# Tile 1's layer-0 expert rows: half of the key rows and all of the value rows served one stage later

## The chip, the cores and the metric

One core of a Trainium2 chip. The metric is the time of one execution in microseconds, as the device reports it; the kernel before was run three times.

## What is computed

One inference step of a two-layer trunk: layer 0 is an RWKV-7 time mixer, layer 1 a GLA mixer, each followed by a product-key expert mixer (PEER). 256 prompt tokens are two tiles of 128 rows (tile 0 and tile 1); 8 decode sequences of 4 tokens are the third tile, "the sample". All arithmetic is float32, D = 1024.

```python
def _peer(h, wq, subkeys, u, v):          # per token
    q = (xt @ wq).reshape(..., 8, 2, 128); s = einsum(q, subkeys)
    s1, i1 = top_k(s[:, :, 0], 16);  s2, i2 = top_k(s[:, :, 1], 16)
    sc, pos = top_k(s1[..., :, None] + s2[..., None, :], 16)
    expert = i1[pos // 16] * 128 + i2[pos % 16];  gate = softmax(sc)
    act = gelu(einsum('thed,td->the', take(u, expert), xt))   # key rows
    return einsum('the,thed->td', gate * act, take(v, expert)) # value rows
# per layer: x = x + gt1 * mix(norm(x));  x = x + gt2 * _peer(norm(x))
```

Each token asks for 8 x 16 = 128 experts, so a tile of 128 tokens gathers 128 "rows" of u and 128 of v, where one row is 128 partitions x 4 KB; the sample, spread over the partitions by four copies, needs 32 of each.

## The kernel before, in words

Everything is one program with hand-written queues for the five engines, tied by semaphores. The order of stages is the same in each queue: ... `core(SAMPLE)`, `out(0, SAMPLE)`, `gla_mixer((0,))`, `out(1, (0,))`, `gla_mixer((1, SAMPLE))`, ... Here `core(t)` is the RWKV mixer of a tile (for the sample in two halves `hh`, each with five attention products, a solve, four state updates, four state stores), `out(li, (t,))` is the output projection, the norm, the query projection in four blocks of weights (2 MB each) and the choice of experts, and `gla_mixer` is the GLA mixer (projections through seven blocks of weights, then `gla` with seven levels that go from engine to engine).

Expert rows are side work inside these stages. GpSimd (`gather`, L720) issues one indirect DMA per row, strictly in the order u(0,0), v(0,0), u(0,1), v(0,1), u(0,S), v(0,S), u(1,0), ... into a ring of eight slots (two groups of four). A slot is filled again only when its row was used (`rows_used`).

- Key rows are used by VectorE, one `tensor_tensor_reduce` each (`row_product`, L1126). `open_rows(li, t, first, count, rate, paired)` opens a stretch of them; each `fill()` (a PSUM tile taken by VectorE) and each `scalar_done()` then serves `rate` of them through `serve` (with `paired`, `fill` alone). `weights_due` serves what is left, multiplies by the gates (`weigh`, after ScalarE's gelu) and builds the diagonals for TensorE (`build`).
- Value rows are used by TensorE in rounds of four rows, eight matmuls a round (`value_round`), which sum into the PSUM bank `total`. `open_values(li, t, rate)` opens them; each `operands()`, `for_vector()` and `for_scalar()` serves `rate` rounds, `rounds_now(n)` does n at once, `rest_values()` the remainder with five clock-raising products after each. A round waits for its four gathers. `add_experts` on VectorE waits for the last round, adds `total` into x and frees it.
- `raise_clock(n)` is n products of constants into a PSUM bank that is not read.

Weights come through two buffers of 2 MB (`wring`), issued by SyncE in order; a load waits for the release of its buffer. Vectors (gates, scales, shifts) come through three slots `vring`, and the order of `mod_vec` on SyncE has to match the order in which VectorE takes them.

In the kernel before, the sample's mixer serves all 128 key rows of tile 1: rows 0 to 63 in half 0 and 64 to 127 in half 1, at rate 4.0, each half closed by `weights_due(0, 1, hh)`. The value rows of tile 1 open at the end of that mixer, go through `out(0, SAMPLE)` (five forced rounds) and `gla_mixer((0,))`, which ends with `rest_values()` and `add_experts(0, 1)`. The sample's 32 key rows are served at rate 7 in `out(1, (0,))`.

## Time and profile before

| | |
|---|---|
| median of 3 runs | 2939.84 us (2929.86 to 2946.71) |
| the profiled execution | 2938.69 us, span 2936.6 us |
| mean granted TensorE clock | 0.802 |
| busy of the span | PE 66%, DVE 54%, ACT 10%, POOL 45% |
| DMA | 840.72 MB, mean 286 GB/s |

The engines' names in the rows: PE is TensorE, PEld its weight loads, DVE VectorE, ACT ScalarE, POOL GpSimd, SPq the SyncE queue. The page shows where the time goes by group; the stretch in question was read from the engines' rows in order of time, since nearly all matmuls have one line (L1939) and only their operands tell them apart: `psum<-arena 128*32` is a value round (16 records), `psum<-pick,ident` is `raise_clock`, `psum<-hT,wring` a query or GLA projection.

### The profile page before, as it was taken

What the parts mean: (1) busy time and instruction counts of PE and PEld (TensorE: products, weight loads), DVE (VectorE), ACT (ScalarE), POOL (GpSimd) and SP (SyncE); (2) the same over time, 40 slices, a digit from 0 to 9 for tenths busy, and PEclk for the clock granted to TensorE, in tenths of its full rate; (3) what the DMA queues carried; (4) which work ended last, traced back from release to release, by engine and by line L of the source; (5) the groups of instructions that cost most, each with busy time, mean ns of one, the idle gap of its engine ahead of it and who ended that gap; (6) DMA issues with size and microseconds to landing.
All of it is one profiled execution on the core that took longest, in us unless ns stands there. A gap on an engine that the chain in (4) does not pass through costs nothing.

```text
span 2936.6 us, 26684 instructions
## 1 busy us (share of the span) xinstructions
PE 1934.3 (66%) x10129; PEld 1224.6 (42%) x10129; DVE 1594.2 (54%) x2987; ACT 280.3 (10%) x442; POOL 1315.3 (45%) x1160
## 2 busy tenths in 40 slices
PE   6889857938868776567667758678247864453533
PEld 2379613427836335354245227363125433350100
DVE  5253386574933646768312147875961738766033
ACT  1111000111100010000100110001100000000000
POOL 0000013442643655656334235556754675467774
PEclk8889979967879887677789879789578986676876
DMA  7520687963789896767998869789888998899997
GB/s 262 206 97 1 212 301 254 327 230 121 250 277 330 306 339 212 254 208 250 341 343 331 308 241 335 265 301 398 292 280 342 407 386 296 277 355 385 409 410 311
DMA packets 303193, 840.72 MB, mean 286 GB/s; under 512 B 46030, under 2 KB 57214, under 8 KB 303068
## 3 DMA queue, kind: packets, MB, share of 16 engines
q0 software_dynamic: 165888, 604.05, 56.5%
q1 hardware_dynamic: 126612, 230.60, 22.2%
q10 hardware_dynamic: 10568, 4.38, 0.6%
q8 instruction: 81, 1.33, 0.2%
q14 instruction: 44, 0.36, 0.0%
HBM read 828.63 MB, written 10.31 MB: 286 GB/s over the span
## 4 chain that ended last, share of the span: by engine, by line
PE 31%; DVE 25%; DMA 21%; POOL 11%; issue 7%; ACT 3%; PEld 1%; SPq 0%; ACTq 0%; DVEq 0%; PEldq 0%; POOLq 0%
PE psum L1939 29%; DVE arena L1126 9%; POOL arena L720 8%; DVE arena L1106 7%; DMA arena<-in_peer_v,idx_v 7%; POOL wring L720 2%; DMA wring<-in_peer_wq 2%; DMA wring<-in_ada_w 2%; DMA wring<-in_gla_w_in 2%; DMA wring<-in_rw_w_rkv 2%; DMA out<-arena 1%; DVE hT L1106 1%; PE psum L1957 1%; DMA hc<-in_peer_v,idx_v 1%; DMA wring<-in_peer_v,idx_u 1%
## 5 line engine op out<-in xcount | busy, mean ns | idle before, releaser
L720 POOL DMA_INDIRECT arena<-in_peer_u,idx_u x560 | 730.3, 1304 | 1058.8 <-DVE acts L1126 498.8
L1939 PE MATMUL psum<-arena 128*32 128x512 f32 (+6 forms) x3662 | 622.0, 569 | 436.9 <-DMA arena<-in_peer_v,idx_v 170.9
L1126 DVE CUSTOM_DVE_ANT_0 arena<-arena,hc 128x1024 f32<-128x1024 f32 x544 | 644.3, 1224 | 83.6 <-DMA arena<-in_peer_u,idx_u 57.1
L720 POOL DMA_INDIRECT arena<-in_peer_v,idx_v x428 | 424.2, 991 | 463.4 <-PE psum L1939 341.4
L1939 PEld LDWEIGHTS psum<-arena 128*32 128x32 f32 (+2 forms) x3662 | 325.0, 171 | 659.5 <-issue 467.1
L1939 PE MATMUL psum<-pick,ident 128*128 128x256 f32 x1038 | 263.5, 409 | 47.2 <-DVEq L1385 37.7
L1939 PE MATMUL psum<-wring,arena 128*32 128x512 f32 (+3 forms) x728 | 216.3, 677 | 79.4 <-DMA wring<-in_peer_v,idx_v 42.4
L1939 PEld LDWEIGHTS psum<-pick,ident 128*128 128x128 f32 x1038 | 206.3, 204 | 134.9 <-issue 57.0
L1939 PE MATMUL psum<-hT,wring 128*128 128x128 f32 (+3 forms) x1824 | 238.0, 293 | 23.3 <-DMA wring<-in_peer_wq 13.6
L1939 PEld LDWEIGHTS psum<-hT,wring 128*128 128x128 f32 (+1 forms) x1824 | 225.8, 198 | 46.3 <-issue 21.3
L1939 PE MATMUL psum<-wring,hT 128*128 128x512 f32 (+1 forms) x480 | 192.4, 560 | 14.5 <-DMA wring<-in_gla_w_in 10.9
L766 ACT ACTIVATE arena<-psum 128x512 f32<-128x512 f32 (+6 forms) x125 | 97.3, 779 | 878.2 <-PE psum L1939 640.5
L1939 PEld LDWEIGHTS psum<-wring,arena 128*128 128x128 f32 (+2 forms) x728 | 87.1, 174 | 205.3 <-issue 188.8
L1939 PEld LDWEIGHTS psum<-wring,hT 128*128 128x128 f32 x480 | 89.5, 205 | 117.0 <-issue 98.8
L1106 DVE TENSOR_TENSOR arena<-arena 128x1024 f32<-128x1024 f32 (+4 forms) x148 | 124.7, 843 | 16.0 <-ACTq L1008 5.5
L1939 PE MATMUL psum<-wring,cT 128*32 128x512 f32 x384 | 68.3, 853 | 64.4 <-DMA wring<-in_ada_w 45.8
L1126 DVE CUSTOM_DVE_ANT_0 arena<-arena,psum 128x1024 f32<-128x1024 f32 x16 | 19.5, 1221 | 139.9 <-DMA arena<-in_peer_u,idx_u 139.2
L1246 DVE MAX8 arena<-psum 128x8 f32<-128x128 f32 x64 | 19.1, 299 | 135.1 <-PE psum L1939 132.7
L1106 DVE TENSOR_TENSOR arena<-psum,vring 128x1024 f32<-128x1024 f32 x12 | 14.7, 1224 | 140.3 <-PE psum L1939 95.6
L1957 PE MATMUL psum<-ident,arena 128*128 128x128 f32 x148 | 29.5, 367 | 80.5 <-DVEq L1642 42.6
L720 POOL DMA_INDIRECT wring<-in_peer_v,idx_v x64 | 61.3, 957 | 20.1 <-issue 18.6
L1112 DVE SCALAR_TENSOR_TENSOR arena<-arena,muT,hT 128x128 f32<-128x128 f32 (+1 forms) x96 | 40.2, 418 | 51.9 <-PEq L2042 48.1
(234 smaller groups left out, 1785.8 us busy)
## 6 DMA issues: line engine op xcount, KB each, us to landing
wring<-in_ada_w SPq DMA_DIRECT2D x24, 2048.0 KB
wring<-in_peer_wq SPq DMA_DIRECT2D x24, 2048.0 KB
wring<-in_rw_w_rkv SPq DMA_DIRECT2D x12, 2048.0 KB
wring<-in_gla_w_in SPq DMA_DIRECT2D x12, 2048.0 KB
wring<-in_rw_wo SPq DMA_DIRECT2D x6, 2048.0 KB
wring<-in_gla_wo SPq DMA_DIRECT2D x6, 2048.0 KB
vring<-mod_d SPq DMA_DIRECT2D x20, 512.0 KB
arena<-in_peer_u,idx_u POOLq DMA_INDIRECT x560, 6.2
```

The costliest lines, as they stand in the source:

```text
L720: pool.indirect_dma_start(slot(s, n), None, v_rows if side else u_rows, bass.IndirectOffsetOnAxis(index, 0)).then_inc(rows_landed[s], 16)
L766: done(act.activation(dst, shaped(fill(cols)[0:rows, :], dst), func, scale=scale), scalar_drained)
L1106: done(dve.tensor_tensor(out, i0, i1, op), s)
L1112: done(dve.scalar_tensor_tensor(out=out, in0=i0, scalar=sc, in1=i1, op0=o0, op1=o1), s)
L1126: dve.tensor_tensor_reduce(slot(s, n), slot(s, n), hidden(li, t), 1.0, 0.0, MUL, ADD, acts[:, (3 * li + t) % 2, col:col + 1]).then_inc(row ...
L1246: done(dve.max(vals[:, 0:8], src))
L1939: return nc.tensor.matmul(out, lhsT, rhs, start=start, stop=stop)
L1957: last = nc.tensor.transpose(ps[:, k * P:(k + 1) * P], src[:, k * P:(k + 1) * P], ident[:])
```

## The change

The number of rows, products and rounds is the same. What moves:

- `core(SAMPLE)`: key rows 0 to 63 of tile 1 run at rate 2.0 over both halves and are closed by `weights_due(0, 1, 0)` in half 1; half 0 has no `weights_due`.
- `out(0, SAMPLE)`: VectorE opens rows 64 to 127 after the norms, at 16 per `fill()`, then rests, weighs and builds. TensorE serves no value round there, fans out the second half's weights after the query blocks, and opens v(0, 1) at rate 0.5.
- `gla_mixer((0,))`: no rest and no `add_experts` at its end.
- `out(1, (0,))`: TensorE makes four rounds after the output projection, one more in each query block, then rests; VectorE adds v(0, 1) after the first two query blocks and then serves all 32 key rows of the sample in one go.
- SyncE: `mod_vec(0, 5)` is issued after the query weights.

```diff
 # SyncE
             vec(row("gla_gnorm"))
-            mod_vec(0, 5)
             out_weights(a["gla_wo"][0])
             gla_out(0)
+            mod_vec(0, 5)
 # ScalarE, core / out
-                    weights_due(0, 1, hh)
+                    if hh:
+                        weights_due(0, 1, 0)
-                if li:
-                    weights_due(*((0, SAMPLE, 0), (1, 0, 1), (1, 1, 1))[t])
+                if li or t == SAMPLE:
+                    weights_due(*((0, SAMPLE, 0), (1, 0, 1), (li, 1, 1))[t])
 # VectorE
-            RATES = {"mix": 14, "core1": 1.9, "core2": 4.0, "enter": 6, "gla": 2.6, "out": 7}
+            RATES = {"mix": 14, "core1": 1.9, "core2": 2.0, "query": 16, "enter": 6, "gla": 2.6, "out": 7}
 # core
-                    weights_due(0, 1, hh)
-                    if hh == 0:
-                        open_rows(0, 1, 64, 64, RATES["core2"])
+                    if hh:
+                        weights_due(0, 1, 0)
 # gla_mixer
-                else:
-                    add_experts(0, 1, add_tmp)
 # out
-                if li and t == 0:
-                    open_rows(0, SAMPLE, 0, SHORT, RATES["out"])
                 if li == 0 and t == SAMPLE:
                     adaln((0,))
+                    open_rows(0, 1, 64, 64, RATES["query"], True)
-                    if li and t < SAMPLE and half == 0:
-                        weights_due(*((0, SAMPLE), (1, 0, 1))[t])
+                    if li and t == 0 and half == 0:
+                        add_experts(0, 1, add_tmp)
+                        open_rows(0, SAMPLE, 0, SHORT, 0)
+                        weights_due(0, SAMPLE)
+                    if li and t == 1 and half == 0:
+                        weights_due(1, 0, 1)
                 if t == SAMPLE:
-                    if li:
-                        rest_rows()
-                        weigh(1, 1, 1)
+                    rest_rows()
+                    weigh(li, 1, 1)
                     ...
+                    build(li, 1, 1)
                     choose(li, SAMPLE, 0, PH // COPIES)
-                    if li:
-                        build(1, 1, 1)
 # TensorE, core / gla_mixer / out
-                    fan_weights(0, 1, hh)
-                if sample:
-                    open_values(0, 1, VALUE_RATES["out"])
+                    if hh:
+                        fan_weights(0, 1, 0)
-                else:
-                    rest_values()
-                if tiles[0]:
-                    rounds_now(4 if li else 1)
+                rounds_now({(0, 1): 1, (1, 0): 4, (1, 1): 4}.get((li, tiles[0]), 0))
-                        rounds_now({(0, SAMPLE): 1, (1, 1): 2}.get((li, tiles[0]), 0))
+                        rounds_now({(1, 0): 1, (1, 1): 2}.get((li, tiles[0]), 0))
+                if li == 0 and tiles[0] == SAMPLE:
+                    fan_weights(0, 1, 1)
+                    open_values(0, 1, VALUE_RATES["out"])
                 if li and tiles[0] == 0:
+                    rest_values()
                     open_values(0, SAMPLE, 0)
```

## Rows read from the trace of the kernel before

**Rows 1.** The page, part 3: gathers' queue: packets, MB, share of 16 engines
```profile
q0 software_dynamic: 165888, 604.05, 56.5%
```

**Rows 2.** Stretches: length, busy (instructions) per engine, granted clock, DMA share, GB/s
```profile
1095.00:1404.00 309.00, 196.75 (x876) 147.17 (x876) 222.96 (x323) 24.00 (x35) 174.90 (x127) 0.70 0.73 236
1404.00:1474.00 70.00, 48.83 (x204) 17.53 (x208) 19.64 (x20) 5.74 (x10) 16.77 (x16) 0.82 0.94 333
1474.00:1574.00 100.00, 72.94 (x536) 50.14 (x536) 12.12 (x17) 5.61 (x10) 42.82 (x45) 0.86 0.93 347
1574.00:1750.00 176.00, 110.83 (x569) 53.39 (x566) 58.07 (x125) 22.82 (x42) 65.60 (x68) 0.84 0.82 294
1750.00:1906.00 156.00, 116.25 (x648) 82.70 (x648) 116.10 (x307) 12.69 (x23) 75.62 (x64) 0.85 0.84 297
2700.00:2850.00 150.00, 72.26 (x428) 16.25 (x420) 12.51 (x21) 0.00 (x0) 112.29 (x120) 0.80 1.03 405
```

**Rows 3.** DVE in order of time, mixer half 0: two attention tiles
```profile
1099.15 1.23 DVE L1106 TENSOR_TENSOR arena<-psum,lt 128x1024 f32<-128x1024 f32 x1 [5.31 <-PE psum L1939]
1105.00 1.22 DVE L1106 TENSOR_TENSOR arena<-psum,low 128x1024 f32<-128x1024 f32 x1
```

**Rows 4.** Groups by line, DVE, 1095 to 1255: count, busy us, mean ns, idle
```profile
L1126 DVE CUSTOM_DVE_ANT_0 arena<-arena,hc 128x1024 f32<-128x1024 f32 x60 | 70.2, 1226 | 1.6 <-DVE arena L1106 0.7 <-DVE arena L1477 0.4 <-DVE hT L1106 0.4
```

**Rows 5.** PE in order of time, mixer half 0, around the clock-raising products
```profile
1115.74 7.14 PE L1939 MATMUL psum<-pick,ident 128*128 128x256 f32 x32
1129.13 3.78 PE L1939 MATMUL psum<-arena 128*128 128x128 f32 x16 [6.25 <-DVEq L1468]
...
1182.90 4.58 PE L1939 MATMUL psum<-pick,ident 128*128 128x256 f32 x10
1187.27 3.74 PE L1939 MATMUL psum<-arena 128*128 128x512 f32 x8
```

**Rows 6.** ACT in order of time: third state copy of each half
```profile
1239.83 1.02 ACT L766 ACTIVATE arena<-psum 64x1024 f32<-64x1024 f32 x1 [13.16 <-DMA out<-arena]
...
1398.19 1.02 ACT L766 ACTIVATE arena<-psum 64x1024 f32<-64x1024 f32 x1 [3.52 <-DMA out<-arena]
```

**Rows 7.** PE in order of time, sample's mixer end to first queries
```profile
1439.41 3.64 PE L1939 MATMUL psum<-wring,cT 128*32 128x512 f32 x16 [7.73 <-DMA wring<-in_ada_w]
...
1458.20 15.18 PE L1939 MATMUL psum<-wring,hT 128*128 128x512 f32 x32
...
1500.83 9.36 PE L1939 MATMUL psum<-hT,wring 128*128 128x128 f32 x64 [5.53 <-DMA wring<-in_peer_wq]
```

**Rows 8.** PE in order of time, GLA levels: first round of two pairs
```profile
1700.35 4.29 PE L1939 MATMUL psum<-arena 128*32 128x512 f32 x24 [5.22 <-DMA arena<-in_peer_v,idx_v]
...
1713.98 4.29 PE L1939 MATMUL psum<-arena 128*32 128x512 f32 x24 [5.56 <-DMA arena<-in_peer_v,idx_v]
```

**Rows 9.** PE, out(1, (0,)): clock-raising products, first query block
```profile
1769.67 15.78 PE L1939 MATMUL psum<-pick,ident 128*128 128x256 f32 x72 [0.30 <-PE psum L1939]
...
1794.35 9.38 PE L1939 MATMUL psum<-hT,wring 128*128 128x128 f32 x64 [1.27 <-ACT arena L766]
```

**Rows 10.** DVE: adaln((0,)) ends; a product that waited; the sample's diagonals
```profile
1498.37 1.22 DVE L1106 TENSOR_TENSOR hc<-hc,vring 128x1024 f32<-128x1024 f32 x1
...
1796.84 1.23 DVE L1126 CUSTOM_DVE_ANT_0 arena<-arena,hc 128x1024 f32<-128x1024 f32 x1 [0.81 <-DMA arena<-in_peer_u,idx_u]
...
1842.08 1.23 DVE L1106 TENSOR_TENSOR arena<-rep,acts 128x1024 f32<-128x1024 f32 x1
```

**Rows 11.** POOL: one gather; gathers by stretch, ns min/median/max, first and last start
```profile
1368.69 1.99 POOL L720 DMA_INDIRECT arena<-in_peer_u,idx_u  x1 [0.31 <-issue]
...
L720 POOL DMA_INDIRECT arena<-in_peer_u,idx_u x126: 933/954/1995, 1085.2 to 1388.7; - x126
DMA to landing us min/median/max: 4.9/5.7/8.0
...
L720 POOL DMA_INDIRECT arena<-in_peer_u,idx_u x17: 933/977/1987, 2637.4 to 2659.9; - x17
```

## The prediction

> **What bounds the kernel now.** I read the stretches first [rows 2]: they give each stage's length, engine load and transfer rate. The sample's mixer (1095 to 1404) is the one with room in the transfers, 236 GB/s, while VectorE is busy 223 of 309 us. From 1404 to 1906 the rates are 333, 347, 294 and 297 GB/s; a stretch in which only rows are gathered reaches 405. So the change takes side work out of the stage where VectorE is the limit and puts it where transfers nearly are. Then I read the engines in order of time. In the mixer VectorE goes from one attention tile to the next in 5.85 us [rows 3]: 1.22 for the tile and four products, each a step of 1.15 (the busy mean is 1.226 [rows 4], neighbours overlap by 0.08). Last I looked at how fast a value round can come: during the levels of tile 0's GLA mixer the same wait on gathers comes back after 13.6 us [rows 8], and two rounds lie in it. That is 2 x 2.1 MB in 13.6 us, 308 GB/s, less than 405: a group of four slots is issued, lands and is used before it is filled again. One row is 604.05 MB / 1152 = 0.524 MB [rows 1]; a round is four of them, at best 6.8 us.
>
> The whole sum below is made against the profiled execution, 2938.7 us (span 2936.6 and 2.1 around it), 1.1 us under the median.
>
> **1. The sample's mixer: -49 us.** Rate 4.0 to 2.0 over 28 services in two halves: 56 of the 112 served products go; the last 8 are left in either kernel. Which were on the path? (a) Attention, per half: 8 products between five tiles, TensorE needs 3.8 us a batch [rows 5], VectorE 1.22 + 2 x 1.15 = 3.5 afterwards, so nearly all is gained: 8 x 1.15 = 9.2 us. The 16 `raise_clock` products behind (7.1 us [rows 5]) still end before VectorE does. (b) Products served while the states are loaded or TensorE computes are hidden today: nothing. (c) From the reduced states to the last update, 14 products go per half, 16 us, but TensorE takes their place twice: its batch and five clock-raising products end only just ahead of 1187.3, and the update after it takes 3.7 [rows 5], so VectorE waits till 1190.9 where today it is ready at 1192.4. I get 9.2 us. Both halves: 2 x 18.4 = 37. (d) Half 0 also loses its 8 rest products, gelu and deal. The third state copy waited 13.2 us for a store in half 0 and 3.5 in half 1 [rows 6]; without gathers behind it I take half 1's figure, 9 less, and 3 for gelu and deal: 12. Bounds: -30 (TensorE replaces more, the store stays slow) to -85 (all 64 products, 73, and 12).
>
> **2. End of that mixer to the end of the output projection: -9.5.** No value round runs and no gather is on the queues. The loads of `ada_w` and `rw_wo` gate TensorE here: one wait is 7.7 us [rows 7]. I take 5 off it, 1.9 for the round before the turn and 2.5 for the second output weight. Bounds -15 to 0.
>
> **3. Norms and queries of the sample: +27.5.** Today TensorE ends the projection at 1473.4 and begins tile 0's GLA mixer at 1574 (100.7 us). Afterwards `adaln((0,))` ends some 18 us behind the projection (today 26, 1499.6 [rows 10]; the rounds between and their waits go). From there VectorE owes 64 products, and TensorE can't go on, because the fan-out of the weights waits for the last. Eight rows lie in the ring; 56 are to come, 29.4 MB, beside four loads of weights, 8.4 MB. At 375 GB/s, midway between 347 and 405 [rows 2], 37.8 MB take 101 us from about +20; the last product, copy, gelu, weighing and fan-out add 7: +128 against 100.7. The wait for the first query weight (5.5 us today [rows 7]) is gone, but that is cover, not gain: the products are what is late now. Bounds: VectorE alone, 18 + 64 x 1.15 + 9 = 101, so 0; every row at 2.04 us, the product that waited 0.81 for its gather [rows 10], 18 + 2 + 114 + 9: +42.
>
> Beside u gathers GpSimd's call takes 933 ns at least, 954 in the median, 1995 at most [rows 11]. The Trainium skill ("SBUF — State Buffer", section "SBUF: two separate sides") states that descriptors of GpSimd's DMAs are not written while VectorE holds the shared port pair, and that the other side then blocks for the whole operation; that speaks against bursts of sixteen products. The median says that it isn't the usual case here. By the rule, applied to every call, this term would be 1.995 + 0.31 us a row, 129 us for 56 rows, 27 more than I take.
>
> **4. Tile 0's GLA mixer: +4.** It has 38 services of half a round, 19 rounds; today 16 are left when it begins. The three more come at the end: one after the levels, one between the two last products, one before the last turn. By slots and the 6.8 us of a round the last ends 8 us later. The q and k blocks lose some 4 of their waits, since their weights have landed. `add_experts` leaves the end; the output projection, which ends where the clock-raising products start, at 1769.4 [rows 9], hides it today, so nothing. Bounds -4 to +20 (three full rounds).
>
> **5. Tile 0's output and query stage: +80.** From the projection's end, P. Today: the diagonals of the sample stand at 1843.3 [rows 10], P + 74. Afterwards: two of the four forced rounds find their rows there, the other two need a pair's period and a share lost to the query weights: P + 21. Then the 15.8 us of `raise_clock(36)` [rows 9], which today run while VectorE norms, come on top: P + 37. Turns, keys and two rounds: first query block at P + 49 (today 1794.35, P + 25). Seven rounds are left, at 7.8 us each (6.8 and what two weight loads take): P + 103. Only then can `add_experts(0, 1)` run, 2.6, and the gathers of the sample's rows follow the last value rows through the same slots. Eight are used by P + 116; the other 24 go at 1.41 us, the step of the 17 calls from 2637.4 to 2659.9 [rows 11]: P + 150, and 4 for gelu and build. P + 154, +80. What follows (the rest of the choice, the sample's eight value rounds under it, the next mixer) stands as it did relative to that point. The moved `mod_vec` is issued well before P + 103 and costs nothing; were it late it would be one 0.5 MB load, under 8 us. Bounds: +55 (transfers at 405 GB/s throughout) to +100 (P at a full pair late, row step of 2.04).
>
> **Sum.** -49 - 9.5 + 27.5 + 4 + 80 = +53: 2938.7 + 53 = 2991.7, say 2991. A check by bytes: 1404 to 1906 moves 156 MB in 502 us, 311 GB/s [rows 2]. With 64 rows more, 33.6 MB, it is 189.6 MB; my sum makes it 604 us, 314 GB/s. It is as if the region kept its rate.
>
> **The rivals.** *There is room* (10%). The moved rows ride in the idle part of the transfers, and 1404 to 1906 keeps its length; only the mixer's gain is left: 2938.7 - 49 = 2890, faster. Its place is the two query stages, its point of decision the mean rate: 189.6 MB in 502 us is 378 GB/s, and it breaks even with today at 551 us, 344 GB/s. For it: 405 is reached where rows alone move. Against it: there the ring has twice the groups, here rounds wait 5.2 and 5.6 us a pair [rows 8], and the stretch before the key rows reopen has no gather at all.
>
> The Trainium skill ("DMA: Bandwidth & Descriptors", section "Where 436 GB/s comes from") gives about 358 GB/s as what a core gets from HBM and says that this side binds; the trace disagrees, 405 over 150 us [rows 2]. By its figure this rival would end at 189.6 / 358 = 530 us and 2918.
>
> *The ring doesn't bind* (14%). The region runs at 336 GB/s, about what the query stage reaches today with both kinds of traffic (347 [rows 2]): 564 us, +62 - 49 = +13: 2952, no change that can be measured.
>
> *Gathers locked out in the bursts* (8%). Each call beside a product takes the longest of [rows 11], 2.3 us with the gap: 27 more in term 3 and 24 x 0.9 = 21 in term 5: 3039.
>
> *The mixer gains little* (6%): TensorE, at a granted clock of 0.70 there [rows 2], becomes the limit in every service: -30 instead of -49: 3010.
>
> **How the numbers follow.** The forecast has 62%, with its own range 2960 to 3025 from terms 1, 3 and 5. For 8 in 10 the range reaches down to the ring rival and up nearly to the locked one: 2942 to 3035. A measurement of this kernel can tell about 0.5%, 15 us, from no change: faster 0.11 (room, and a little of the lower tail), same 0.13, slower 0.76.
>
> **What the profile after would show.** Attention tiles 3.6 to 3.8 us apart in the mixer and its end near 1355; GpSimd without gathers from there to the norms; 64 products in four bursts, TensorE waiting before tile 0's GLA mixer near 1592 - 49 = 1543; the levels at 13.6 us a pair as now; in out(1, (0,)) the 72 clock-raising records behind four rounds, and 32 products in one run that waits for gathers, some 80 us later against P. I would be wrong if the pair's period fell under 10 us, if the bursts ran at 1.15 us a product, or if the stages after that took up the delay.

## The result, and the profile after

The kernel before took 2942.85 us (median of 4, 2929.86 to 2946.71), the changed one 2996.95 us (median of 4, 2993.64 to 2999.52): ratio 1.020, 95% interval 1.0168 to 1.0233, so slower by 54 us. The profiled execution of the changed kernel took 2996.5 us, the forecast was 2991. The sum of the forecast was right within 6 us, in part by luck: two of its five terms were too small by 11 and 14 us, on opposite sides.

The page of the changed kernel: its span, the engines' busy time, and the gathers' DMA queue (packets, MB, share of 16 engines). The same 604.05 MB are gathered [rows 1], over 57.5 us more.

```profile
span 2994.1 us, 26688 instructions
PE 1934.6 (65%) x10129; PEld 1221.0 (41%) x10129; DVE 1599.9 (53%) x2987; ACT 281.6 (9%) x443; POOL 1311.5 (44%) x1160
...
q0 software_dynamic: 165888, 604.05, 54.9%
```

The stretches of the changed kernel, columns as in [rows 2], cut at the same events of the program: the sample's mixer, its output projection, its norms and queries, tile 0's GLA mixer, tile 0's output and query stage.

```profile
1095.00:1344.00 249.00, 178.66 (x875) 135.30 (x873) 148.92 (x197) 23.30 (x30) 83.85 (x64) 0.79 0.52 163
1344.00:1406.00 62.00, 44.35 (x136) 16.72 (x136) 19.07 (x19) 5.67 (x9) 0.00 (x0) 0.76 0.69 243
1406.00:1537.00 131.00, 55.47 (x353) 51.10 (x352) 93.75 (x160) 8.02 (x16) 90.61 (x64) 0.68 0.93 347
1537.00:1731.00 194.00, 135.52 (x654) 63.34 (x654) 56.85 (x113) 24.08 (x44) 74.88 (x77) 0.84 0.82 294
1731.00:1898.00 167.00, 84.88 (x593) 56.16 (x592) 62.48 (x140) 8.11 (x11) 84.74 (x83) 0.77 0.87 313
```

The mixer fell from 309 to 249 us: VectorE is busy 149 of them instead of 223, the granted clock is 0.79 instead of 0.70, and the transfers run at 163 GB/s. The last three stretches moved at 347, 294 and 313 GB/s. [Rows 2] has 347, 294 and 297 in stretches that end elsewhere. Cut at the events of the last two, the kernel before has

```profile
1574.00:1769.00 195.00, 128.56 (x609) 61.76 (x606) 67.48 (x140) 23.84 (x43) 70.44 (x71) 0.83 0.79 282
1769.40:1842.10 72.70, 55.68 (x384) 51.88 (x384) 50.19 (x126) 7.39 (x11) 37.07 (x29) 0.89 0.94 338
```

Tile 0's GLA mixer takes in 2 MB more in the same time. In the other two stages the moved rows got no faster transfers; they got time.

TensorE in half 1 of the mixer, in order of time: the batch of the last attention tile, clock-raising products, the next batch, an update's batch, a state transpose, the fan-out of the weights that closes the mixer.

```profile
1237.33 2.05 PE L1938 MATMUL psum<-arena 128*128 128x128 f32 x16 [1.50 <-DVE hc L1107]
1239.22 7.07 PE L1938 MATMUL psum<-pick,ident 128*128 128x256 f32 x32
1249.52 2.05 PE L1938 MATMUL psum<-arena 128*128 128x128 f32 x16 [3.23 <-DVEq L1469]
...
1303.19 3.60 PE L1938 MATMUL psum<-arena 128*128 128x512 f32 x8
...
1328.14 1.92 PE L2265 MATMUL psum<-ident,arena 128*64 128x128 f32 x8 [5.60 <-DVEq L1504]
...
1344.26 1.12 PE L1938 MATMUL psum<-acts,pick 128*128 128x64 f32 x4 [4.96 <-DVEq L1286]
```

The same events in the kernel before:

```profile
1280.10 7.07 PE L1939 MATMUL psum<-pick,ident 128*128 128x256 f32 x32
1295.20 3.78 PE L1939 MATMUL psum<-arena 128*128 128x128 f32 x16 [8.03 <-DVEq L1468]
...
1355.14 3.60 PE L1939 MATMUL psum<-arena 128*128 128x512 f32 x8
...
1404.48 0.91 PE L1939 MATMUL psum<-acts,pick 128*128 128x64 f32 x3 [3.31 <-DVEq L1285]
```

The mixer ends 60 us earlier (1404.5 to 1344.3). The difference stands at 5 us when half 0's clock-raising products start, 41 at half 1's (1280.1 to 1239.2), 46 at the batch behind, 52 at the update's batch, 60 at the end.

The two places where it is given back. First TensorE before tile 0's GLA mixer, and GpSimd's gathers between 1406 and 1530 (the form of [rows 11]):

```profile
1534.03 1.97 PE L1938 MATMUL psum<-acts,pick 128*128 128x64 f32 x8 [47.25 <-DVEq L1286]
1537.27 3.78 PE L1938 MATMUL psum<-hT,wring 128*128 128x128 f32 x16 [1.28 <-ACT wf L800]
```

```profile
L720 POOL DMA_INDIRECT arena<-in_peer_u,idx_u x56: 933/1666/1993, 1427.2 to 1524.9; - x56
...
DMA to landing us min/median/max: 5.8/8.4/11.6
```

TensorE stands still for 47 us until VectorE has made and weighed the 64 sums. The second block says that the 56 calls took 933, 1666 and 1993 ns (least, median, most). The mixer's end to the first product of the GLA mixer was 1404.5 to 1574 and is 1344.3 to 1537.3.

Then out(1, (0,)), TensorE in order of time: the first two forced rounds, the third, the fourth, the 72 clock-raising products, the first query block, the last value rounds. The gap in brackets is the wait before the row.

```profile
1731.70 3.64 PE L1938 MATMUL psum<-arena 128*32 128x512 f32 x32 [0.56 <-PE psum L1938]
1747.75 3.64 PE L1938 MATMUL psum<-arena 128*32 128x512 f32 x16 [12.41 <-DMA arena<-in_peer_v,idx_v]
1755.87 3.64 PE L1938 MATMUL psum<-arena 128*32 128x512 f32 x16 [4.47 <-DMA arena<-in_peer_v,idx_v]
1759.44 15.89 PE L1938 MATMUL psum<-pick,ident 128*128 128x256 f32 x72
...
1790.65 7.41 PE L1938 MATMUL psum<-hT,wring 128*128 128x128 f32 x64
...
1834.71 4.69 PE L1938 MATMUL psum<-arena 128*32 128x512 f32 x24 [7.31 <-DMA arena<-in_peer_v,idx_v]
1839.24 7.31 PE L1938 MATMUL psum<-hT,wring 128*128 128x128 f32 x64
1846.48 1.92 PE L1938 MATMUL psum<-arena 128*32 128x512 f32 x16
```

And VectorE behind them: the addition of the value sums, the sample's first and last key products, its diagonals.

```profile
1848.64 1.22 DVE L1107 TENSOR_TENSOR arena<-psum,vring 128x1024 f32<-128x1024 f32 x1 [1.80 <-PEq L1870]
...
1851.37 1.22 DVE L1127 CUSTOM_DVE_ANT_0 arena<-arena,hc 128x1024 f32<-128x1024 f32 x1
...
1894.12 1.23 DVE L1127 CUSTOM_DVE_ANT_0 arena<-arena,hc 128x1024 f32<-128x1024 f32 x1 [0.41 <-DMA arena<-in_peer_u,idx_u]
...
1897.26 1.22 DVE L1107 TENSOR_TENSOR arena<-rep,acts 128x1024 f32<-128x1024 f32 x1
```

The diagonals stand at 1897.3 instead of 1842.1: 55 us late. The span is 57.5 us longer, so the stages behind them neither take up nor add more than 2 us.

### The profile page after: what moved, and what is told of

Same layout as the page of the kernel before. It is cut to its first block, busy times and chain, and to the rows that moved or that the text cites. A ratio compares the mean times of both kernels' runs of the same rounds, so it can differ in the third digit from the quotient of the medians.

```text
span 2994.1 us, 26688 instructions
## 1 busy us (share of the span) xinstructions
PE 1934.6 (65%) x10129; PEld 1221.0 (41%) x10129; DVE 1599.9 (53%) x2987; ACT 281.6 (9%) x443; POOL 1311.5 (44%) x1160
## 3 DMA queue, kind: packets, MB, share of 16 engines
q0 software_dynamic: 165888, 604.05, 54.9%
## 4 chain that ended last, share of the span: by engine, by line
PE 34%; DVE 21%; DMA 19%; POOL 14%; issue 7%; ACT 3%; PEld 1%; SPq 0%; ACTq 0%; DVEq 0%; POOLq 0%; PEldq 0%
PE psum L1938 32%; POOL arena L720 12%; DMA arena<-in_peer_v,idx_v 7%; DVE arena L1107 6%; DVE arena L1127 6%; POOL wring L720 2%; DMA wring<-in_gla_w_in 2%; DMA wring<-in_ada_w 2%; DMA wring<-in_rw_w_rkv 2%; DMA hc<-in_peer_v,idx_v 1%; DMA wring<-in_peer_wq 1%; DVE hT L1107 1%; ACT arena L766 1%; DMA wring<-in_peer_v,idx_u 1%; PE psum L1956 1%
## 5 line engine op out<-in xcount | busy, mean ns | idle before, releaser
L1938 PE MATMUL psum<-arena 128*32 128x512 f32 (+7 forms) x3662 | 616.6, 569 | 468.9 <-DMA arena<-in_peer_v,idx_v 172.9
L1938 PEld LDWEIGHTS psum<-arena 128*32 128x32 f32 (+2 forms) x3662 | 318.1, 169 | 695.0 <-issue 520.3
L1938 PE MATMUL psum<-wring,hT 128*128 128x512 f32 (+1 forms) x480 | 194.2, 563 | 17.8 <-DMA wring<-in_gla_w_in 12.4
L1938 PE MATMUL psum<-acts,pick 128*128 128x64 f32 x64 | 13.1, 371 | 114.3 <-DVEq L1286 114.3
L1107 DVE TENSOR_TENSOR arena<-arena,psum 128x512 f32<-128x512 f32 (+2 forms) x45 | 35.1, 780 | 72.5 <-PE psum L1938 71.3
```

Source lines behind the costliest of these rows:

```text
L1107: done(dve.tensor_tensor(out, i0, i1, op), s)
L1938: return nc.tensor.matmul(out, lhsT, rhs, start=start, stop=stop)
```

## The experiments

Each group of experiments ran on one chip with its own runs of the kernel before (medians 2928.17, 2930.45 and 2933.27 us for the three groups), so ratios are compared across groups and times within one. The verdicts rest also on three stretches of each kernel's one profile, in us: the mixer's end, from there to "the fan-out" (TensorE's first use of the weights of tile 1's rows 64 to 127), and from there to "the diagonals" of the sample.

| kernel | mixer's end | to the fan-out | to the diagonals |
|---|---|---|---|
| changed | 1344.3 | 189.8 | 363.2 |
| changed, again | 1340.2 | 187.1 | 359.7 |
| rate 4.0 | 1353.7 | 188.6 | 368.6 |
| no clock-raising | 1350.3 | 188.0 | 345.7 |
| rows early | 1342.5 | 172.0 | 358.6 |
| choosing first | 1340.9 | 189.1 | 382.2 |
| last part undone | 1338.7 | 185.5 | 352.0 |
| half value rows | 1335.4 | 187.0 | 328.9 |
| half key rows | 1342.4 | 188.3 | 355.2 |
| narrow products | 1344.0 | 182.5 | 360.3 |
| two repairs | 1340.4 | 181.4 | 351.5 |
| two repairs, last part undone | 1346.2 | 183.7 | 356.6 |

One profile is one execution. Kernels that have a stretch in common differ in it by this much: the mixer's end 1335.4 to 1350.3 (eleven at rate 2.0; the kernel before has 1404.5, and 1395.7 without clock-raising products in a later stage), to the fan-out 185.5 to 189.8 (seven), to the diagonals 355.2 to 368.6 (six). A difference is read as an effect only where it lies outside.

**The clock-raising products.** First group.

```diff
-                raise_clock(36 if li and tiles[0] == 0 else 12)
+                raise_clock(0 if li and tiles[0] == 0 else 12)
```

> The kernel after without the 36 clock-raising products between the four forced rounds and the turns of out(1, (0,)). Theory (they lie on the path now, 15.8 us, but give the ring time to fill: the nine rounds behind them are then bound by the ring at 6.8 us and more): the first of the nine comes some 14 us earlier, the last some 8 to 12 earlier: 2985 to 2989. Rival (the clock falls and takes it back: query blocks at the lower granted clock, 4 x 7 us more): 2997 to 3010. Rival (ring alone binds all thirteen rounds, nothing is gained): 2997.

Measured: 2985.69 us, ratio 1.0206 (1.0175 to 1.0237). The time is as expected, but the ratio is not under the changed kernel's (1.020 and 1.021), so no gain in the whole time is shown. The stretch from the fan-out to the diagonals is 345.7 us instead of 359.7 and 363.2, 14 to 18 less, where 8 to 12 were expected; that is 10 less than the shortest of the six. This profile's mixer ended 6 us late, without any edit there. The same edit in the kernel before, third group:

> The kernel before without its 72 clock-raising products in out(1, (0,)). Theory (there they run while VectorE norms, so they are covered, and they lie bare only in the changed kernel, where they come behind four forced rounds): within 0.3% of the kernel before, between 0.997 and 1.004. Rival (they cost their 16 us in both kernels): 0.995.

Measured: 2935.88 against 2933.27 us, ratio 1.0008 (0.9984 to 1.0031), as expected. TensorE in order of time in that kernel, first transpose and first query block after the projection:

```profile
1771.90 1.94 PE L1957 MATMUL psum<-ident,hc 128*128 128x128 f32 x8 [16.70 <-DVEq L1236]
...
1781.40 10.33 PE L1939 MATMUL psum<-hT,wring 128*128 128x128 f32 x64 [1.27 <-ACT arena L766]
```

Where the products were, TensorE now waits 16.7 us for VectorE. In the kernel before they are covered; in the changed one they lie bare in a stage whose order is otherwise set by gathers. The same 72 instructions changed their price because four forced rounds were put ahead of them.

**The rate in the mixer.** First group: `"core2": 2.0` to `4.0`.

> The kernel after with the mixer's rate at 4.0 again: rows 0 to 63 are all served in half 0, none in half 1. The total number of products in the mixer is that of the kernel after. Theory (VectorE sets the pace where products lie between its tiles, 22 of 28 services on the path, TensorE takes over below some 3.8 us a tile): half 0 loses the 18 us that rate 2.0 gave it, half 1 gains less than that, since below two products a tile TensorE's 3.8 us and its clock-raising products bind: some 5 us. So about 13 us slower than the kernel after, 3010. Rival (each product on the path costs its 1.15 us wherever it lies): no change, 2997. Rival (TensorE binds already, and the gain in the mixer came from the missing gelu and store wait alone): no change either, but then half 0 must be as long as in the kernel after, and here the attention tiles must be 3.7 us apart in spite of four products.

Measured: 2997.42 us, ratio 1.0235 (1.0218 to 1.0252). The mixer ends at 1353.7, 9 us later, where 13 were expected; but the kernel without clock-raising, whose mixer is untouched, has 1350.3, and the ratio's interval overlaps the changed kernel's. So a net effect of the rate of 0 to 10 us is left open. The halves show more. VectorE in order of time, the first two attention tiles of this kernel, then of the changed one:

```profile
1101.22 1.23 DVE L1107 TENSOR_TENSOR arena<-psum,lt 128x1024 f32<-128x1024 f32 x1 [5.21 <-PE psum L1938]
1107.07 1.22 DVE L1107 TENSOR_TENSOR arena<-psum,low 128x1024 f32<-128x1024 f32 x1
```

```profile
1100.30 1.23 DVE L1107 TENSOR_TENSOR arena<-psum,lt 128x1024 f32<-128x1024 f32 x1 [6.44 <-PE psum L1938]
1103.85 1.22 DVE L1107 TENSOR_TENSOR arena<-psum,low 128x1024 f32<-128x1024 f32 x1
```

The tiles are 5.85 us apart with four products and 3.55 with two, so the second rival (TensorE binds already) is refuted. From half 0's first attention tile to half 1's this kernel needs 149 us where all with rate 2.0 need 126 to 131, some 20 more (18 were expected). From there to the mixer's end it needs 104 where they need 115 or more: 11 are won back where 5 were expected, although the last eight products fall into half 1, and not none. What pays is that 64 rows have left the mixer.

**Rows 64 to 127 earlier.** First group; the rows open in `core(SAMPLE)` ahead of the two modulations, ten per service.

```diff
                 dve.sem_inc(region_free, 1)
+                if sample:
+                    open_rows(0, 1, 64, 64, RATES["query"], True)
                 for li, k in END_MODS[t]:
                     modulation(li, k)
```

> The kernel after, but rows 64 to 127 open at the end of the sample's mixer, before its two modulations, at 10 per filled tile: 30 of the 64 products and their gathers fall into the stretch that has no gather at all. Theory (the query stage of the sample is bound by gathers plus weights, 37.8 MB in some 100 us; 30 rows less are 15.7 MB, 42 us, of which the products before the modulations and longer weight loads give back some 12): tile 0's GLA mixer begins about 30 us earlier, 2965 to 2970. Rival (the transfers of that stretch are full as they are, so weights come late by what the gathers take): under 10 us gained, 2990. Rival (VectorE's 1.15 us a product binds the query stage): 30 x 1.15 = 35 us less there, all of it lost again in the stretch before: 2995.

Measured: 2975.13 us, ratio 1.0158 (1.0139 to 1.0176): a gain by the ratio, but 5 us above the expected range. The mixer's end to the fan-out is 172.0 us, 15 to 18 less, about half of the 30 that were expected. The products cost something too: the projection ends at 1419.4 instead of 1406.1. VectorE in order of time, the last product of the second service, the second modulation, the first product of the third service, the gated addition:

```profile
1395.96 1.23 DVE L1127 CUSTOM_DVE_ANT_0 arena<-arena,hc 128x1024 f32<-128x1024 f32 x1 [0.80 <-DMA arena<-in_peer_u,idx_u]
1397.11 1.21 DVE L1107 TENSOR_TENSOR vring<-psum,vring 9x1024 f32<-9x1024 f32 x1
...
1416.45 1.23 DVE L1127 CUSTOM_DVE_ANT_0 arena<-arena,hc 128x1024 f32<-128x1024 f32 x1 [18.14 <-DMA vring<-mod_d]
...
1427.92 1.22 DVE L1107 TENSOR_TENSOR arena<-psum,vring 128x1024 f32<-128x1024 f32 x1
```

The second service's products wait for their gathers, most of them 2.04 us apart, and stand ahead of the second modulation, which comes at 1397.1 instead of 1381.1. ScalarE's queue stands at the store of that vector until then, and its copy, for which TensorE waits 14.07 us ahead of the projection, comes behind the store. The ten products of the third service then hold the gated addition from 1419.4, when the projection's result was there, to 1427.9.

**Choosing before adding.** First group; `choose` of half 0 goes ahead of `add_experts(0, 1)` in out(1, (0,)), on ScalarE's side too.

> The kernel after, but in out(1, (0,)) VectorE chooses the first half's experts before it adds tile 1's experts and serves the sample's 32 rows. Theory (VectorE is idle there, waiting for value rounds; the choice of 22 us fits into the wait by some 10 us, between its second key block and the last round): 8 to 12 us less, and the key rows of tile 0 are known 60 us earlier, though the ring cannot take them yet: 2985 to 2989. Rival (the path runs through the sample's gathers and not through VectorE after them, so that the choice was hidden under the eight value rounds): no change, 2997.

Measured: 3006.13 us, ratio 1.0277 (1.0236 to 1.0319): the worst of all; from the fan-out to the diagonals 382 us, 19 to 22 more, where 10 less were expected. VectorE in order of time in that kernel, the choice's first sum, the addition, the first product:

```profile
1839.05 1.23 DVE L1110 TENSOR_TENSOR arena<-arena 128x1024 f32<-128x1024 f32 x1
...
1862.71 1.22 DVE L1110 TENSOR_TENSOR arena<-psum,vring 128x1024 f32<-128x1024 f32 x1
...
1865.44 1.22 DVE L1130 CUSTOM_DVE_ANT_0 arena<-arena,hc 128x1024 f32<-128x1024 f32 x1
```

The idle time that I wanted to fill isn't at the addition. The addition in the changed kernel waits only 1.8 us (its row above), because the scores that the choice needs reach VectorE only at 1818 and 1839 us, beside the third and the fourth query block, between which the last rounds stand. The choice now runs from 1839 to 1862.7 ahead of the addition and of the sample's products, whose slots stay filled and unused so long.

**The changed kernel again, and its last part undone.** Second group. The first sets the reference on this chip.

> The kernel after itself, beside the three experiments of this call and on their chip: about 1.02 times the kernel before.

Measured: 2988.85 us, ratio 1.0212 (1.0164 to 1.0261). In the second, `rest_values()` and `add_experts(0, 1)` close `gla_mixer((0,))` again and out(1, (0,)) is as before.

> The kernel after with its last part undone: all value rounds of tile 1 rest at the end of tile 0's GLA mixer, add_experts stands there, and out(1, (0,)) is that of the kernel before, with the sample's key rows at rate 7. Theory (the ring sets 6.8 us a round wherever the rounds stand, and in out(1, (0,)) they hide next to nothing): 13 rounds at the mixer's end cost 13 x 6.8 = 88 us, and the 94 us that out(1, (0,)) is longer in the kernel after come back: 6 us less than the kernel after, between 12 less and 4 more. Rival (the query blocks hide part of the rounds, as the change means them to): 20 to 30 us slower than the kernel after. Rival (the lump of 32 key rows is the costly part, not the rounds): 30 us faster.

Measured: 2984.81 us, ratio 1.0187 (1.0141 to 1.0234), 4 us under the one above by the medians, with overlapping intervals, and 8 by the last stretch, 3 less than the shortest of the six. The rounds beyond what fits beside the levels cost nearly the same at either place: here they come 11.7 to 13.8 us a pair with clock-raising products between. Neither of the two large rivals (20 to 30 us slower, 30 faster) is borne out. That the late place of the rounds costs anything is not shown; the same undoing on top of the two repairs, below, came out 10 us the other way.

**Half the bytes of the value rows.** Second group; each gather of tile 1's value rows brings 512 of 1024 columns.

```diff
-    pool.indirect_dma_start(slot(s, n), None, v_rows if side else u_rows,
+    part = side and (li, t) == (0, 1)
+    pool.indirect_dma_start(slot(s, n)[:, 0:512] if part else slot(s, n), None,
+                            half_rows if part else v_rows if side else u_rows,
```

> The kernel after, but each gather of tile 1's layer-0 value rows moves half a row (128 x 2 KB, a wrong half at that), so the output differs; work and order are otherwise the same. 128 rows carry 33.6 MB less. Theory (a pair of rounds takes issue, landing and use in turn, and the landing of 5.7 us is mostly not bytes): the pair at the levels falls from 13.6 to about 11 us; over the 32 rounds some 35 us less than the kernel after, and half of that is contention with weights that goes. Rival (bytes bind): the pair falls to 7 us, and 33.6 MB at 314 GB/s are 107 us less. Rival (issue on GpSimd binds, 1.24 us a call): the pair stays above 13 us, under 10 us gained.

Measured: 2957.24 us, ratio 1.0092 (1.0064 to 1.0120), 32 us less than the changed kernel in the same group, with 35 expected; 31 of them lie between the fan-out and the diagonals. TensorE in order of time, first rounds of two pairs during the levels, and the first three forced rounds:

```profile
1644.01 4.63 PE L1941 MATMUL psum<-arena 128*32 128x512 f32 x24 [1.99 <-DMA arena<-in_peer_v,idx_v]
...
1655.36 3.50 PE L1941 MATMUL psum<-arena 128*32 128x512 f32 x16 [3.07 <-DMA arena<-in_peer_v,idx_v]
...
1699.45 3.64 PE L1941 MATMUL psum<-arena 128*32 128x512 f32 x32 [0.56 <-PE psum L1941]
1713.09 3.64 PE L1941 MATMUL psum<-arena 128*32 128x512 f32 x16 [9.99 <-DMA arena<-in_peer_v,idx_v]
```

A pair takes 11.4 us instead of 13.6 (in the changed kernel as in [rows 8]), so half the bytes are worth 2.2 us of it. If the other half is worth as much, an estimate, the bytes carry some 4.5 of the 13.6, and call, fixed part of the landing and use the rest. Gathers from 1640 to 1700 land 4.4 us after their issue in the median, 6.0 with whole rows. The third forced round still waits 9.99 us. So bytes are a part of a pair's price and the cycle of the slots the larger one; over the whole kernel half the bytes still gave 32 of the 58 us back.

**Half the bytes of the key rows.** Second group; the same edit for rows 64 to 127 of tile 1's key rows.

> The kernel after, but the gathers of key rows 64 to 127 of tile 1 move half a row each (128 x 2 KB, not the right half), so the output differs. 16.8 MB less in the sample's query stage, whose 131 us moved 45 MB at 347 GB/s. Theory (transfers bind there): VectorE's 64 products then take some 1.3 us each, and the stage ends near 18 + 64 x 1.3 + 9 = 110 us: about 20 us less than the kernel after, all of it between the output projection and tile 0's GLA mixer. Rival (VectorE or GpSimd's calls bind, at 1.6 to 2.0 us a row beside VectorE): under 6 us gained. Rival (bytes alone bind): 16.8 MB at 347 GB/s, 48 us less, which VectorE's own 1.15 us a product forbids beyond 30.

Measured: 2985.92 us, ratio 1.0201 (1.0144 to 1.0259), 3 us under the changed kernel in the same group; the mixer's end to the fan-out 188.3 us instead of 187.1. GpSimd's gathers, then the stretch from 1425 to 1525, columns as above, both of this kernel:

```profile
L722 POOL DMA_INDIRECT arena<-in_peer_u,idx_u x56: 942/1569/1991, 1423.1 to 1523.8; - x56
```

```profile
1425.00:1525.00 100.00, 32.32 (x270) 30.19 (x269) 72.44 (x122) 2.13 (x5) 83.39 (x55) 0.69 0.70 228
```

The changed kernel has in this stretch:

```profile
1425.00:1525.00 100.00, 40.34 (x286) 38.20 (x284) 74.62 (x123) 2.13 (x5) 81.05 (x56) 0.69 0.97 369
```

228 GB/s instead of 369, and the stage is as long, where 20 us less were expected. So the transfers are not alone what binds it. GpSimd is busy 83 of 100 us with 55 calls, and with 0.3 us between calls that is all its time. That left GpSimd's calls, lengthened beside VectorE's products, as the theory for the third group.

**Narrow products.** Third group; the 64 products work on 128 columns, the gathers stay whole.

```diff
-    dve.tensor_tensor_reduce(slot(s, n), slot(s, n), hidden(li, t), ...
+    w_ = 128 if (li, t) == (0, 1) and col >= 64 else D
+    dve.tensor_tensor_reduce(slot(s, n)[:, 0:w_], slot(s, n)[:, 0:w_], hidden(li, t)[:, 0:w_], ...
```

> The changed kernel, but each of the 64 products of tile 1's rows 64 to 127 works on 128 of the 1024 columns; the gathers stay whole. (The output differs: seven eighths of these sums are left out.) The VectorE instruction falls from 1.23 us to a quarter or less, while GpSimd makes the same calls and the same bytes move. Theory (the bursts hold up GpSimd's calls, about 1.8 us a row): most calls take 0.93 us again, median under 1.1 instead of 1.57 to 1.68; a row comes every 1.3 us or so; the fan-out before tile 0's GLA mixer stands about 25 us earlier than in the changed kernel (between 15 and 35), and the ratio to the kernel before is about 1.013 instead of 1.020 to 1.022. Rival (the ring: issue, landing and use of a group of four, whatever VectorE holds): calls may shorten, but the stage only loses the products' own time in each group's cycle, under 15 us, and the ratio stays at 1.016 or more. Rival (bytes): nothing changes.

Measured: 2991.07 us, ratio 1.0207 (1.0163 to 1.0252), the same as the changed kernel. Gathers and stretch of this kernel:

```profile
L720 POOL DMA_INDIRECT arena<-in_peer_u,idx_u x56: 933/936/958, 1425.2 to 1514.5; - x56
...
DMA to landing us min/median/max: 5.5/10.0/17.2
```

```profile
1425.00:1525.00 100.00, 36.04 (x278) 33.88 (x276) 20.68 (x130) 2.63 (x6) 59.09 (x64) 0.70 1.00 390
```

Half of the theory held and half fell. The calls do take 0.94 us when VectorE's instruction is short, every one of them, so it is the wide product that lengthens them. But the time is not won: now the DMA share is 1.00 at 390 GB/s, a gather lands after 10 us in the median, and the products wait for that (in the trace most steps between calls are again 2.04 us). From the mixer's end to the fan-out it is 5 to 7 us less than in the two profiles of the changed kernel, where 25 were expected. The key rows sit at two limits of nearly the same size: GpSimd's calls beside products, and the transfers. Taking either away alone gives nothing (half the bytes) or at most 7 us (narrow products). Both at once was not tried, so that the two together make up the stage's length is argued.

**Two repairs together.** Third group: rows 64 to 127 open behind the modulations at 13 per service, and no clock-raising products.

> The changed kernel with two repairs: tile 1's rows 64 to 127 open behind the two modulations at the mixer's end and go at 13 per service instead of 16 per service behind the norms, so 13 products fall where VectorE waits for the output projection; and the 72 clock-raising products of out(1, (0,)) are left out. Theory: the two gains seen alone add up, 13 (clock) and about 20 (early rows) of 57: ratio near 1.009 (1.006 to 1.013), still slower than the kernel before. Rival (both gains are the same wait): 1.014 to 1.016.

Measured: 2973.40 us, ratio 1.0129 (1.0095 to 1.0162), at the upper end of what was expected. The clock part came (351.5 us in the last stretch, 8 to 12 less, and 4 less than the shortest of the six), the early rows gave 6 to 8 instead of 20. VectorE in order of time, the first of the 13 products:

```profile
1394.51 1.22 DVE L1127 CUSTOM_DVE_ANT_0 arena<-arena,hc 128x1024 f32<-128x1024 f32 x1 [14.12 <-DMA vring<-mod_d]
```

The wait of 24 us that they were to fill is, for its first 14, a wait for a vector that has just been stored and comes back, and it comes ahead of the products in VectorE's order. They run from 1394.5 to 1411.2, and the projection's result was there at 1401.1: the gated addition comes 10 us late.

> The same two repairs, and the rest of tile 1's value rounds and their addition back at the end of tile 0's GLA mixer, with the sample's key rows served from there as before. Theory: 4 to 6 us better than the kernel with the two repairs alone, ratio near 1.007 (1.003 to 1.012). If it beats the kernel before (under 0.997), the loss is in where the rounds stand and not in the 64 rows and 16 rounds that no longer fit beside other work.

Measured: 2982.98 us, ratio 1.0159 (1.0118 to 1.0201). The 4 to 6 us were not seen: the median is 10 us above the one without the undoing. The intervals of the two overlap, and an effect of this size is too small for these runs. Neither beats the kernel before. I found no form of this change that does.

## Why the prediction was right, and where it was not

The terms of its sum beside what the two profiles show, in us (P is the end of tile 0's output projection, 1769.4 before and 1731.1 now):

| step | predicted | measured |
|---|---|---|
| 1. the sample's mixer | -49 | -60 (end 1404.5 to 1344.3) |
| 2. to the end of the projection | -9.5 | -7 (68.9 to 61.8) |
| 3. norms and queries of the sample | +27.5 | +30.5 (100.7 to 131.2) |
| 4. tile 0's GLA mixer | +4 | -1.5 (195.4 to 193.9) |
| 5. tile 0's output and query stage | +80 | +93.5 (P + 72.7 to P + 166.2) |
| behind the diagonals | 0 | +2 |
| sum | +53 | +57.5 |

Step 1 was too small, mostly in its item (b), and part of the difference is the execution's. From half 1's clock-raising products to VectorE's first instruction on the loaded states (1280.1 to 1329.2 before, 1239.2 to 1279.0 now) the time fell from 49.1 to 39.7 us, 9 less, where I took nothing. Of these, 4.8 lie ahead of the next batch: the products behind the last attention tile were on the path, and VectorE came to that tile 2.7 us after TensorE had ended it, now it is 0.2. Another 3.4 come in the next two batches, 3.78 and 3.68 us before and 2.05 each now. That is TensorE's lower and upper level (a granted clock of 0.58 and 1.00 in those stretches), and not VectorE's work; other executions of the changed code lack a part of it (from the clock-raising products to TensorE's first instruction on a state 16.9 to 20.4 us in eleven profiles, 25.1 before). The products served while the states load were hidden, as said: VectorE then waits 19.4 us for TensorE, now 20.5. What I did price in (a) and (c) came out: the attention tiles stand 3.55 us apart instead of 5.85, and from VectorE's first instruction on the states to TensorE's first transpose behind the last update (L2266, now L2265) 59.3 us became 49.2, 10 less where I took 9.2. From half 0's clock-raising products to half 1's it is 36 less (164.4 to 128.7), where the items give 9.2 + 12 + 9.2 = 30; the kernel before without its later clock-raising products has 160.2 there, and its third state copy waits 7.2 us for the store instead of 13.2. So 6 of item (d)'s 9 us are not sure to be the change's. Counted from the first attention tile, the mixer took 305 and 298 us in the two profiles without the change, and 242 to 253 in the eleven with rate 2.0: a gain of 45 to 64. The forecast of 49 lies inside what executions scatter. The rival "the mixer gains little" is refuted: the granted clock rose from 0.70 to 0.79, with TensorE busy 179 of 249 us instead of 197 of 309.

Step 2 held in size, and only half in its split. No gathers run there (POOL is idle in 1344 to 1406), but TensorE's three waits for `ada_w` fell only from 12.7 to 10.7 us, 2 where I took 5. What went besides is the four value rounds ahead of the projection, 8.2 us of TensorE, of which I had counted one.

Step 3 had the right size by an argument that was only half right. I had 37.8 MB at 375 GB/s; 369 GB/s and a DMA share of 0.97 are what the stretch shows, and the narrow products show that this limit is real. But half the bytes gave nothing, so a second limit stands beside it, GpSimd's calls: a median of 1.67 us beside bursts of sixteen products, 97.7 us for 55 steps, 1.78 us a row. I had taken the median of 0.95 us from [rows 11], measured where four products stood between other work, as the usual case in bursts too. That reading failed. The rule that I weighed there (the Trainium skill, "SBUF — State Buffer", section "SBUF: two separate sides") says that GpSimd can't write descriptors while VectorE holds the shared ports, as in its 2-port modes; of a VectorE instruction with two SBUF inputs, as the product is, it says that it contends only with a GpSimd operation that reads SBUF. The calls are lengthened, 0.94 us without wide products and up to 1.99 with them; by which of the two no run here shows. The price on every call, 2.3 us a row, is not seen, and of the 27 us that it would have added 3 came. The rival "gathers locked out in the bursts" was therefore right that the calls lengthen, too high in how much (1.67 us in the median), and wrong on the time.

Step 4: the three more rounds cost nothing that can be seen. In that stretch the transfers run at 294 GB/s, where the kernel before has 282.

Step 5 was too small by 14 us, all of it gathered by the end of the last value round. The forced rounds end at P + 28.4 (21 predicted): the third waits 12.4 us for its rows. The clock-raising products came on top as said, and taking them out gave 14 to 18 us back. The first query block starts at P + 60 (49) and the last round ends at P + 117 (103): the seven rounds between took 8.2 us each, not 7.8. The sample's last 24 rows then kept the step that I took: 34.4 us for 24 steps, 1.43 us each (1.41), and the diagonals end at P + 167 (154). So the gather cycle was the right mechanism, and its cost was mis-sized: 7 of the 14 us lie in the forced rounds, 3 between the clock-raising products and the first query block, 4 in the seven rounds beside query weights. The profile of before shows no pair under such a load, which is the likely reason; the bound of +100 held it.

The rival "the ring doesn't bind" is refuted, and more sharply by half the bytes, which still left the kernel 0.9% slower. So is "there is room": from the mixer's end to the diagonals, 1344 to 1897, the changed kernel moved at 306 GB/s, the kernel before at 314 (1404 to 1842). The check by bytes had 314 GB/s up to the event that stood at 1906; up to there, now at 1963.5, the rate is 305.

Taken without their signs the step errors in the table come to 38 us, and 4.5 of them are left in the sum. The paths and waits of the forecast were the right ones, save for step 2's split and step 3's second limit; that the number is within 6 us is luck on top of that.

## What to carry to other kernels

Side work may be taken out of a stage with a large gain (here 45 to 64 us) and still lose, if what stands in its new place is a pipeline with a fixed cycle and no slack: count the cycles of the slots (here 13.6 us for two groups of four), and not the bytes alone. Filler such as clock-raising products is free only in the gap that it was written for; when the order around it changes, price it again. And where a resource looks like the limit, ask what is near its limit beside it: with the transfers' bytes halved, or the calls shortened, the stage of the key rows lost 0 and at most 7 us, since the other one was left.

## What was unexpected of the hardware

A GpSimd gather call took 0.93 to 0.96 us when VectorE's products were 128 columns wide and 1.67 us in the median (1.99 at most) when they were 1024 wide and in bursts, 1.57 with half the bytes; 0.95 in the median where four such products stood between other work [rows 11]. Half the bytes of a row shortened the landing from 6.0 to 4.4 us only.
